# Expert rows of U and V fetched in pairs, with the loops unrolled and every V row summed on TensorE

### Which function is being tuned?

```python
def block_fn(xb):                       # 128 tokens at a time
    q = (xb @ wq).reshape(T, PEER_HEADS, 2, PEER_KHALF)
    s = jnp.einsum('thpc,hpnc->thpn', q, keys)
    v1, i1 = lax.top_k(s[:, :, 0], 16)
    v2, i2 = lax.top_k(s[:, :, 1], 16)
    cand = (v1[..., :, None] + v2[..., None, :]).reshape(T, PEER_HEADS, 256)
    cidx = (i1[..., :, None] * 128 + i2[..., None, :]).reshape(T, PEER_HEADS, 256)
    sc, pos = lax.top_k(cand, 16)
    idx = jnp.take_along_axis(cidx, pos, axis=-1)
    gate = jax.nn.softmax(sc, axis=-1)
    ug = jnp.take(u_tab, idx, axis=0)                     # u_tab: 16384 x 1024
    act = jax.nn.gelu(jnp.einsum('td,thkd->thk', xb, ug), approximate=False)
    vg = jnp.take(v_tab, idx, axis=0)
    return jnp.einsum('thk,thkd->td', gate * act, vg)
# afterwards: x = x + peer_ffn(h); rmsnorm(x, norm_f_w)
```

### What does the change do?

The loops over slots are written out in full, so buffers, indices and counts of waits are constants. The ring becomes 12 pairs of buffers, one for the U row and one for the V row of a slot, and GpSimd fetches both one behind the other straight from the table of indices. Work goes in groups of four slots: four dots, GELU on four, weights on four, four diagonals (of eight buffers), four products. `ADDED = None` leaves no V row to VectorE; each of the four tiles has two PSUM banks of its own. The choices of the next tile are spread over the groups, and their register copies and the small copies named `let_through` are gone. The final norm of a tile runs during the next tile, with its two buffers laid over `chip.hT`.

```diff
-RING = 16
+ROWS = 12
+GROUP = 4
+DIAGS = 8
+ADDED = None
 class Choice:
-    def let_through(self):
-        self.dve.tensor_copy(self.gatekeeper[:], self.iota[:, 0:1])
     def top16(self, done, values, rest, n, out, index):
-        self.let_through()          # four times
     def sides(self, done, t, h):
-        done(self.dve.tensor_copy(self.mine[:]..., self.scores[:, t, bass.ds(h * (2 * NKEYS), 2 * NKEYS)]))
-        done.wait()
-        self.top16(done, self.mine, self.left, 2, self.top, self.topi)
+        mine = self.scores[:, t, h * 2 * NKEYS:(h + 1) * 2 * NKEYS].rearrange("p (a n) -> p a n", n=NKEYS)
+        self.top16(done, mine, self.left, 2, self.top, self.topi)
...
 def experts(...):
-        ring = sb("row_ring", [P, RING, D])
+        ring = sb("row_ring", [P, ROWS, 2, D])
 # gpsimd
-                            pool.tensor_copy(now[:, lo:lo + HALF], idx[:, t, bass.ds(i * RING + lo, HALF)]) \
-                                .then_inc(idx_ready, 1)
-                            pool.wait_ge(idx_ready, i * 4 + (n * TURNS * 4 + half * 2 + 1))
-                            pool.tensor_tensor(gatekeeper[:], now[:, lo:lo + 1], now[:, lo:lo + 1],
-                                               ALU.add).then_inc(idx_ready, 1)
-                            for s in range(lo, lo + HALF):
-                                pool.indirect_dma_start(
-                                    ring[:, s, :], None, A["peer_u"] if kind == "u" else A["peer_v"],
-                                    bass.IndirectOffsetOnAxis(ap=now[:, s:s + 1], axis=0)).then_inc(row[s], 16)
+                    for n in range(NS):
+                        t, s, r = n // SLOTS, n % SLOTS, n % ROWS
+                        if s % TOPK == 0 and (t or s // TOPK == PH - 1):
+                            pool.wait_ge(picked, t * PH + s // TOPK - (PH - 2))
+                        at = bass.IndirectOffsetOnAxis(ap=idx[:, t, s:s + 1], axis=0)
+                        if n >= ROWS:
+                            pool.wait_ge(dotted, n - ROWS + 1)
+                        pool.indirect_dma_start(ring[:, r, 0, :], None, A["peer_u"], at).then_inc(u_row[r], 16)
+                        if n >= ROWS:
+                            if (n - ROWS) % GROUP == ADDED:
+                                pool.wait_ge(v_added, added_before(n - ROWS) + 1)
+                            else:
+                                pool.wait_ge(v_multiplied, multiplied_before(n - ROWS) + 1)
+                        pool.indirect_dma_start(ring[:, r, 1, :], None, A["peer_v"], at).then_inc(v_row[r], 16)
 # vector
+                    for G in range(NS // GROUP):
+                        t, part = G * GROUP // SLOTS, G % (SLOTS // GROUP)
+                        if part == 0:
+                            gates(t)
+                        for n in range(G * GROUP, (G + 1) * GROUP):
+                            dot(n)
+                        h, piece = divmod(part, TOPK // GROUP)
+                        if t + 1 < TT:
+                            if piece == 0:
+                                choice.sides(done, t + 1, h)
+                            elif piece == 1:
+                                choice.pairs(done)
+                            elif piece == 2:
+                                choice.names(done, t + 1, h, picked)
...
+                        weigh(G)        # waits for the GELU of the four, multiplies by the gates
 # scalar
+                        at = slice(G * GROUP, (G + 1) * GROUP)
+                        act.wait_ge(dotted, at.stop)
+                        act.activation(coef[:, at], dots[:, at], ACT.Gelu).then_inc(gelu_done, 1)
+                        act.wait_ge(coef_ready, G + 1)
+                        for n in range(at.start, at.stop):
...
+                            if m >= DIAGS:
+                                act.wait_ge(v_multiplied, m - DIAGS + 1)
+                            act.activation(diag[:, m % DIAGS, :], chip.ident[:], ACT.Copy,
+                                           scale=coef[:, n:n + 1]).then_inc(diag_ready, 1)
 # tensor
+                    for n in range(NS):
...
+                        pe.wait_ge(v_row[r], 16 * (n // ROWS + 1))
+                        pe.wait_ge(diag_ready, m + 1)
                         for b2 in range(2):
+                            last = pe.matmul(chip.ps[:, 2 * t + b2, :], diag[:, m % DIAGS, :],
+                                             ring[:, r, 1, b2 * 512:(b2 + 1) * 512], start=s == 0, stop=ends)
+                        last.then_inc(v_multiplied, 1)
```

More of the change, by code:

```diff
@@ L1439, in _ @@
                     dve.wait_ge(iota_ready, 1)
+                    done = Steps(dve, v_step)
                     for h in range(PH - 1):
                         dve.wait_ge(s_out, 2 * h + 2)
-                        done = Steps(dve, v_step, h * Choice.STEPS)
                         choice.sides(done, 0, h)
-                        choice.pairs(done, 0, h)
+                        choice.pairs(done)
                         choice.names(done, 0, h, picked)
                     dve.wait_ge(picked, PH - 1)
-PASSES = tuple((kind, t) for t in range(TT) for kind in "uv")
@@ L1450, with added_before @@
[L1450 to L1453, removed]
+ROWS = 12
+GROUP = 4
+DIAGS = 8
+ADDED = None
+def added_before(n):
+    return n // GROUP if ADDED is not None and n % GROUP <= ADDED else -(-n // GROUP) if ADDED is not None else 0
 def experts(nc, chip, A, h2, scores, idx, gate, iota):
+    NS = TT * SLOTS
+    multiplied_before = lambda n: n - added_before(n)
     with ExitStack() as ctx:
         sb = lambda name, shape, dt=F32: ctx.enter_context(buffer(nc, name, shape, dt))
-        ring = sb("row_ring", [P, RING, D])
[L1467 to L1472, removed]
+        ring = sb("row_ring", [P, ROWS, 2, D])
+        dots = sb("dots", [P, NS])
+        coef = sb("coef", [P, NS])
+        diag = sb("diag", [P, DIAGS, P])
@@ L1473, in experts @@
         sums = sb("gate_sum", [P, PH])
-        gatekeeper = sb("gatekeeper", [P, 1], U32)
-        gain = sb("norm_f_gain", [P, D])
-        junk = sb("norm_f_squares", [P, D])
+        gain, junk = chip.hT[:, 0:2, :].rearrange("p k s -> p (k s)"), chip.hT[:, 2:4, :].rearrange("p k s -> p (k s)")
         st = sb("norm_f_stats", [P, 4, TT])
[L1478 to L1484, removed]
+        with stage(nc, *[f"u{i}" for i in range(ROWS)], *[f"v{i}" for i in range(ROWS)], "picked", "v_step", "dotted",
+                   "v_multiplied", "v_added", "exped", "gelu_done", "coef_ready", "diag_ready", "x_taken",
+                   "gain_in", "squared", "mean_ready", "rooted") as sems:
+            u_row, v_row = sems[0:ROWS], sems[ROWS:2 * ROWS]
+            (picked, v_step, dotted, v_multiplied, v_added, exped, gelu_done, coef_ready, diag_ready, x_taken,
+             gain_in, squared, mean_ready, rooted) = sems[2 * ROWS:]
@@ L1488, in _ @@
                 def _(sp):
-                    sp.dma_start(gain[:], A["norm_f_row"].partition_broadcast(P)).then_inc(gain_in, 16)
+                    sp.dma_start(gain, A["norm_f_row"].partition_broadcast(P)).then_inc(gain_in, 16)
                 @block.gpsimd
                 def _(pool):
[L1493 to L1507, removed]
-                            pool.tensor_copy(now[:, lo:lo + HALF], idx[:, t, bass.ds(i * RING + lo, HALF)]) \
-                                .then_inc(idx_ready, 1)
-                            pool.wait_ge(idx_ready, i * 4 + (n * TURNS * 4 + half * 2 + 1))
-                            pool.tensor_tensor(gatekeeper[:], now[:, lo:lo + 1], now[:, lo:lo + 1],
-                                               ALU.add).then_inc(idx_ready, 1)
-                            for s in range(lo, lo + HALF):
-                                pool.indirect_dma_start(
-                                    ring[:, s, :], None, A["peer_u"] if kind == "u" else A["peer_v"],
-                                    bass.IndirectOffsetOnAxis(ap=now[:, s:s + 1], axis=0)).then_inc(row[s], 16)
@@ L1530, in _ @@
                     choice = Choice(dve, sb, scores, idx, gate, iota)
[L1531 to L1549, removed]
@@ L1551, in weights, with dot @@
-                    def weights(t):
-                        done = Steps(dve, v_step, steps)
+                    done = Steps(dve, v_step)
+                    def dot(n):
+                        r = n % ROWS
+                        dve.wait_ge(u_row[r], 16 * (n // ROWS + 1))
+                        dve.tensor_tensor_reduce(ring[:, r, 0, :], ring[:, r, 0, :], h2[:, n // SLOTS, :], 1.0, 0.0,
+                                                 ALU.mult, ALU.add, dots[:, n:n + 1]).then_inc(dotted, 1)
@@ new lines, in add_row @@
+                    def add_row(n):
+                        r, t = n % ROWS, n // SLOTS
+                        dve.wait_ge(v_row[r], 16 * (n // ROWS + 1))
+                        if added_before(n):
+                            dve.wait_ge(v_added, added_before(n))
```

(148 more changed lines are left out.)

19 lines of the change are left out of this document (5 added, 14 removed).

### What did one profiled run look like?

The page is one execution under the profiler, slowest core; times in us unless marked ns, Lnnn a source line. Parts: engine busy times, 40 slices in busy tenths (PEclk is TensorE's granted clock), DMA queues, the critical chain, the costliest instruction groups (busy, mean ns, idle before and its releaser), DMA issues. The chain is left out here.

```text
span 4219.5 us, 39309 instructions
## 1 busy us (share of the span) xinstructions
PE 2899.0 (69%) x12736; PEld 2132.4 (51%) x12736; DVE 2273.1 (54%) x4460; ACT 934.2 (22%) x1606; POOL 1497.4 (35%) x1454
## 2 busy tenths in 40 slices
PE   7689799782049206900970198797799979857998
PEld 6389799671023102300330034655687877546876
DVE  4655554457766776677667623254455322365543
ACT  3322122130012001100210022242333222344332
POOL 0322021036887888788778873000000000000000
PEclk9899799786579658955995599886899989568999
DMA  3200000126899989989998896200222312002222
GB/s 118 104 16 1 23 9 1 60 95 210 299 329 364 327 311 353 359 311 323 363 359 310 317 369 228 78 1 26 88 96 83 91 65 62 30 25 95 99 75 89
DMA packets 188256, 692.29 MB, mean 164 GB/s; under 512 B 21168, under 2 KB 21424, under 8 KB 182256
## 3 DMA queue, kind: packets, MB, share of 16 engines
q0 software_dynamic: 147456, 536.94, 35.1%
q1 hardware_dynamic: 40688, 153.85, 10.7%
HBM read 681.24 MB, written 9.47 MB: 164 GB/s over the span
## 5 line engine op out<-in xcount | busy, mean ns | idle before, releaser
L1701 PE MATMUL ps<-row_ring,diag 128*128 128x512 f32 x1536 | 693.8, 605 | 900.5 <-ACT diag L1660 871.1
L1701 PEld LDWEIGHTS ps<-row_ring,diag 128*128 128x128 f32 x1536 | 284.2, 192 | 1310.5 <-ACT diag L1660 906.0
L1536 DVE CUSTOM_DVE_ANT_0 row_ring<-row_ring,h 128x1024 f32<-128x1024 f32 x512 | 627.3, 1227 | 221.1 <-DMA row_ring<-in_peer_u_dram,idx_now 211.2
L1515 POOL DMA_INDIRECT row_ring<-in_peer_u_dram,idx_now x512 | 625.5, 1222 | 146.0 <-issue 136.9
L1202 POOL TENSOR_TENSOR x_res<-x_res,post_normed 128x1024 f32<-128x1024 f32 x8 | 18.6, 2346 | 1612.6 <-DVE post_normed L1189 1612.6
L1515 POOL DMA_INDIRECT row_ring<-in_peer_v_dram,idx_now x512 | 526.5, 1028 | 145.7 <-issue 135.6
L1547 DVE SCALAR_TENSOR_TENSOR x_res<-row_ring,coef,x_res 128x1024 f32<-128x1024 f32 x128 | 164.7, 1287 | 327.5 <-DMA row_ring<-in_peer_v_dram,idx_now 327.5
L164 PE MATMUL ps<-h_parts,up_parts 128*128 128x512 f32 x704 | 276.1, 392 | 15.3 <-DVE up_parts L176 15.3
L165 PE MATMUL ps<-h_parts,up_parts 128*128 128x512 f32 x704 | 275.4, 391 | 0.0
L166 PE MATMUL ps<-h_parts,up_parts 128*128 128x512 f32 x704 | 275.3, 391 | 0.0
L1660 ACT ACTIVATE diag<-ident,coef 128x128 f32<-128x128 f32 x384 | 149.4, 400 | 501.9 <-PE ps L1701 496.3
(11 more groups left out here) (468 smaller groups left out, 5758.4 us busy)
## 6 DMA issues: line engine op xcount, KB each, us to landing
up_ring<-in_ffn_w_up_dram SPq DMA_DIRECT2D x44, 1024.0 KB, 4.8
row_ring<-in_ffn_w_down_dram SPq DMA_DIRECT2D x44, 512.0 KB, 3.5
w_ring<-in_w_in_dram SPq DMA_DIRECT2D x20, 512.0 KB, 3.5
w_ring<-in_peer_wq_dram SPq DMA_DIRECT2D x16, 512.0 KB, 3.5
row_ring<-in_peer_u_dram,idx_now POOLq DMA_INDIRECT x512, 6.0
row_ring<-in_peer_v_dram,idx_now POOLq DMA_INDIRECT x512, 6.2
w_ring<-in_od_w_qk_dram SPq DMA_DIRECT2D x16, 512.0 KB, 3.6
fed<-rwkv_scratch SPq DMA_DIRECT2D x8, 768.0 KB, 4.9
```

Of the source, the lines that this page charges most:

```text
L1515: pool.indirect_dma_start(ring[:, s, :], None, A["peer_u"] if kind == "u" else A["peer_v"], bass.IndirectOffsetOnAxis(ap=now[:, s:s + 1], ...
L1536: dve.tensor_tensor_reduce(ring[:, s, :], ring[:, s, :], h2[:, t, :], 1.0, 0.0, ALU.mult, ALU.add, dots[:, s:s + 1]).then_inc(u_used, 1)
L1701: last = pe.matmul(chip.ps[:, bank + b2, :], diag[:, s, :], ring[:, s, b2 * 512:(b2 + 1) * 512], start=False, stop=False, skip_group_check ...
```

### What were the times without the change?

| what | value |
| --- | --- |
| measured time, median of 3 runs | 4214.49 us (4205.32 to 4226.21) |
| span of the profiled execution | 4219.5 us |
| first and last row fetch of the stage | 980.9 and 2580.7 us |
| busy over the whole span: PE, DVE, ACT, POOL | 2899.0, 2273.1, 934.2, 1497.4 us |
| bytes in the queue of the row fetches | 536.94 MB |
| row fetches | 512 of U, 512 of V |

### What was predicted before the run?

GpSimd's queue and the DMA engines bound the fetch stage together; with copies and small adds gone, transfers pace it at 1.42 us a fetch, 1,454 us, so 146 us less plus a few at the ends: 4,065 us, range 4,020 to 4,125.

### Faster or slower?

The kernel now needs 4.3% less time.

The kernel after takes 4,030.57 us, the median of 4 runs (4,015.95 to 4,038.82), against 4,219.58 us before on the same chip. The ratio is 0.9565 with a 95% interval of 0.9529 to 0.9601: faster by 189 us. The profiled execution has a span of 4,037.1 us against 4,219.5 us, 182.4 us less.

A forecast was written before the change was run, and what follows sets the result against it.

The forecast's parts named there:

- Filling the waits of a pass is worth nothing by itself: TensorE and ScalarE wait 871 us and 861 us for a pass's dots, but fetches go on meanwhile; no gain claimed.
- GpSimd's copies and small adds are what the stage can lose: On GpSimd's queue: the change removes its index copy and small add, 65.0 + 80.3 us.
- The transfers then set the pace: In the fetch stage: 536.9 MB at about 372 GB/s is 1,443 us; 1.42 us a fetch, 1,454 us, taken.
- GpSimd needs about 1.35 us a fetch: On GpSimd's queue after the change: about 1.35 us expected per fetch, with contention of 512 dots kept.
- 1,270 us of undisturbed fetches: On GpSimd's queue: 0.94 us a fetch plus 0.30 us of issue, 1.24 us for each of 1,024 fetches.
- contention with the dots: On GpSimd's fetches: contention of 512 VectorE dots kept, mean 1,221 ns against 1,028 ns.
- one long fetch: On GpSimd: a fetch behind a copy and small add took 1.93 us, against 0.94 us.
- whether VectorE had room: VectorE has room: U stretches hold it 76% busy at most; a fetch pair now lasts 2.84 us.
- The way to slower, TensorE at the lower clock: TensorE at clock 0.50 throughout: 3.6 us a V row, kernel near 4,465 us; thought unlikely, slower overall given 0.05.
- the 1.81 us assumed: On TensorE: 1.81 us for each of 512 V rows, 925 us at the full clock, within the stage.

### Why was the prediction right, and where a step of it failed?

The forecast was 4,065 us (4,020 to 4,125) and the kernel takes 4,030.6 us: way and range held, and the gain was 34 us larger than forecast. Two of its steps were off in opposite directions, so that it came this near is in part luck, as told below.

**Main cause.** The stage lasts as long as GpSimd's stream of instructions: 1,024 fetches, the gaps before them, whatever else stands in the stream, and the time for which VectorE's long operations with two inputs in SBUF hold it. From the first fetch to the last it took 1,599.8 us before and 1,414.6 us after. Of these 185 us, 158 us are GpSimd's index copies and small adds with their gaps, which are gone. The fetches take 48 us less, and 40 us of holds were due to the 128 adds of V rows that VectorE no longer makes; the gaps before the fetches grew by 20 us. With the copies put back alone the kernel took 4,160.8 us, with one V row of four put back on VectorE alone 4,153.0 us, with both 4,242.7 us, against 4,030.6 us with neither and 4,207 to 4,220 us for the kernel before beside these runs. So what is left of the change without these two parts (pairs, groups and unrolled loops) gave nothing. That either part would gain as much when taken out of the kernel before alone was not run.

**Filling the waits of a pass is worth nothing by itself.** Right here. TensorE and ScalarE used to wait over 860 us for the dots of whole passes; with the pairs and groups but the copies and adds back, the kernel was at 1.0066 of the one before.

**GpSimd's copies and small adds are what the stage can lose.** Right in kind. The forecast counted them as 145 us and expected the transfers to cap the gain. Put back alone they cost 130 us.

**"The transfers then set the pace" at 1.42 us a fetch.** This step failed. The forecast took the DMA engines, busy 98% at 365 GB/s, for full, and got 1,454 us for the stage; it took 1,414.6 us, and this 39 us is the miss. With half the bytes the DMA engines were busy 63% and the stage got longer, not shorter (1,511 us). Their real limit showed with dots whose second input came from PSUM, which held no fetch: 409 GB/s, 1.28 us a fetch. There rows landed 15.9 us after their issue, in the kernel after 6.3 us: that, and not the busy share, told a full queue.

The Trainium skill, page "DMA: Bandwidth & Descriptors", section "Anatomy of one DMA — SWDGE (gpsimd) path", fits the moving part of such a transfer as bytes over 436 GB/s, an estimate of 1.20 us for 512 KB. The 1.28 us measured at the limit is near it, and is what decides.

**GpSimd needs about 1.35 us a fetch.** The pace measured is 1.38 us, and it is GpSimd's. The forecast added to 1,270 us of undisturbed fetches a contention with the dots, read from U fetches of 1,221 ns against V fetches of 1,028 ns. For 512 dots that is 99 us, and it came to about 1.35 us a fetch. The term was of the right kind and too small, since the V fetches that it compared with were held too: the fetches of the kernel after are held for 141 us by its dots, and 1,270 + 144 us of excess is the 1,414 us measured. By its own 1.35 us the forecast would have had some 1,382 us for the stage and a kernel of about 3,997 us, under its range. The transfers' false limit, 39 us too long, covered this miss of some 32 us the other way.

The forecast also gave a wrong reason for one long fetch: it laid 1.93 us to the copy and small add in front of it. The trace of the kernel before shows what did it:

```profile
2570.57 1.28 DVE L1547 SCALAR_TENSOR_TENSOR x_res<-row_ring,coef,x_res 128x1024 f32<-128x1024 f32 x1 [3.71 <-DMA row_ring<-in_peer_v_dram,idx_now]
2570.78 1.93 POOL L1515 DMA_INDIRECT row_ring<-in_peer_v_dram,idx_now  x1
```

The fetch began 0.21 us into VectorE's add, which ended at 2571.85, and ended 0.86 us after it. For the same reason the forecast had no term for moving VectorE's V rows to TensorE; it only asked whether VectorE had room. In the kernel before these adds held fetches for 40 us. In the kernel after, putting them back costs 122 us: the fetches took 1,226 us instead of 1,104 us, as the adds held 78 us and the dots behind them 185 us, from 141 us. When the dots read their second input from PSUM, as long and as many as before, the fetches took 0.94 us each and the kernel 3,946.1 us, which shows the cause.

The Trainium skill, page "SBUF — State Buffer", section "Who interferes with whom", says that a VectorE instruction with two SBUF inputs contends with a GpSimd instruction that reads SBUF, since its second input comes through the shared read interface. The traces agree: an indirect fetch has its indices in SBUF, and takes 1.24 us in the mean when it starts in such a dot, 0.94 us otherwise and with the input in PSUM.

**The way to slower, TensorE at the lower clock.** It did not come. In stretches of 100 us TensorE is busy 67 to 78% and is granted 0.84 to 0.91 in the mean, where the forecast's rival had the lower level, 0.50, all along. A V row takes 1031.7/512 = 2.02 us, not the 1.81 us assumed, and GpSimd waited only 16 us for it.

### What carries over to other kernels?

Where fetches come from GpSimd, add up its instructions and gaps over the stage. If they fill it, as here, take that stream for the bound first, even where the DMA engines are shown as 98% busy. Then look at what VectorE runs as each long fetch starts. Operations with two inputs in SBUF can cost time on GpSimd as well, and moving one input to PSUM (84 us here) or the operation to another engine (122 us here) was worth more than the overlap of engines, which alone gave nothing. Judge transfers by their time from issue to landing (6.3 us with room left, 15.9 us at the limit) and by a run with half the bytes. Do not count a hold by the number of operations alone: it depends on when fetches meet them.

### What did the runs show of the hardware that was not expected?

- Half the bytes made the kernel 109 us slower: 495 fetches started in a dot and took 1.41 us in the mean, against 465 and 1.24 us. V fetches had a median of 1,366 ns against 976 ns. Rows landed after 3.7 us instead of 6.3 us, which is the likely reason, not tested by itself.
- 128 more operations of 1.29 us with two inputs in SBUF cost 122 us, 0.95 us each, while the 512 dots of 1.23 us cost 141 us in all. Of the 122 us the added ones held 78 us; the rest is that dots now held for longer.
- A VectorE operation of 1.22 us that read its second input from PSUM held no fetch (468 cases, 0.947 us at most), nor did one of 0.69 us with a single input (25 cases, 0.94 us).
- GpSimd's own small operations are held too: in the kernel before, 140 of its 256 index copies and small adds met a dot or an add of VectorE and took 0.89 us in the mean, the others 0.20 us.
- A DMA busy share of 0.99 stood beside 371 to 383 GB/s, and 1.03 beside 409 GB/s, for the same kind and number of packets: a share near 1 did not mean that no more could be moved.
